# Attention scores from two products a block: rounded keys on both halves of the partitions, queries and their low part side by side

### What is the reference?

```python
h = rmsnorm(x, g_mix_pre) * (1.0 + scale_m) + shift_m
q, k, v, u = split(h @ w_in)             # q, k, v: 512 wide, 8 heads of 64
# per head, in blocks of 128 queries:
z = einsum('bhqd,bhkd->bhqk', qb, kb) / sqrt(64)
log1m = where(mask, -softplus(z), 0.0)   # mask: strictly earlier keys
after = cumsum(log1m, reverse=True) - log1m
w = where(mask, exp(log_sigmoid(z) + after), 0.0)
out = einsum('bhqk,bhkd->bhqd', w, vb)
```

### What does the change do?

`kh` gives way to two tiles, `kk_even` and `kk_odd`, one for each parity of the pair, 128 partitions by two heads by 512. For head e, slice e holds the rounded keys on the partitions 64e to 64e+63, as before, and a copy of them on the other 64. `qh` and `ql` give way to `qq_even` and `qq_odd`: slice e holds the high part of head e's queries on its own partitions and their low part on the other 64. `kl` stays.

The scores of a block are then two products: one of 128 rows (keys' high part, twice, with the queries' high and low parts), one of 64 rows (keys' low part with the queries' high part). Within a part all blocks take the first product, then all take the second.

ScalarE writes each high part of q and k in two instructions of 64 partitions, and after a wait for the rounded keys two more that copy them to the other partitions (semaphore `kk_ready`, for which `scores` waits). VectorE writes each low part in two instructions; for k it is a plain subtraction. The counts of `qkl_ready` double. For k0 the copies stand behind `h1_high` 6 and 7 and ahead of `late`.

```diff
+        def rows_of(e):
+            return slice(64 * e, 64 * e + 64)
+        def k_high(p, e, other=False):
+            return kk[p % 2][rows_of(1 - e if other else e), e, :]
+        def q_high(p, e):
+            return qq[p % 2][rows_of(e), e, :]
+        def q_low(p, e):
+            return qq[p % 2][rows_of(1 - e), e, :]
...
             def scores(h):
-                p, r = h // 2, slice(64 * (h % 2), 64 * (h % 2) + 64)
-                pe.wait_ge(qkl_ready, 2 if p == 0 else lows(nth("k", p)))
+                p, e = h // 2, h % 2
+                pe.wait_ge(kk_ready, p + 1)
+                pe.wait_ge(qkl_ready, 4 if p == 0 else 2 * lows(nth("k", p)))
...
                     for j, c in blocks:
-                        for i, (ks, qs) in enumerate(((kh, qh), (kh, ql), (kl, qh))):
-                            mm = pe.matmul(AXf[:, c:c + T - j * P], ks[r, p % 2, j * P:(j + 1) * P], qs[r, p % 2, j * P:T],
-                                           start=j != 3 and i == 0, stop=False, skip_group_check=True)
+                        pe.matmul(AXf[:, c:c + T - j * P], kk[p % 2][:, e, j * P:(j + 1) * P], qq[p % 2][:, e, j * P:T],
+                                  start=j != 3, stop=False, skip_group_check=True)
+                    for j, c in blocks:
+                        mm = pe.matmul(AXf[:, c:c + T - j * P], kl[rows_of(e), p % 2, j * P:(j + 1) * P],
+                                       qq[p % 2][rows_of(e), e, j * P:T], start=False, stop=False, skip_group_check=True)
...
             whole_q(0)
-            act.activation(kh[:, 0, :], PR[:, 1, :], ACT.Identity, bias=bias[:, 1:2]).then_inc(qkvu_ready, 1)
+            for e in range(2):
+                ins = act.activation(k_high(0, e), PR[rows_of(e), 1, :], ACT.Identity, bias=bias[rows_of(e), 1:2])
+            ins.then_inc(qkvu_ready, 1)
             h1_high(6)
             h1_high(7)
+            act.wait_ge(qkvu_ready, 1)
+            for e in range(2):
+                ins = act.activation(k_high(0, e, other=True), k_high(0, e), ACT.Copy)
+            ins.then_inc(kk_ready, 1)
...
-                    ins = act.activation(qh[:, p % 2, :], PR[:, u % 2, :], ACT.Copy, scale=0.125)
+                    for e in range(2):
+                        ins = act.activation(q_high(p, e), PR[rows_of(e), u % 2, :], ACT.Copy, scale=0.125)
                 elif kind == 1:
-                    ins = act.activation(kh[:, p % 2, :], in_bank(u), ACT.Copy)
+                    for e in range(2):
+                        ins = act.activation(k_high(p, e), in_bank(u)[rows_of(e), :], ACT.Copy)
...
                 ins.then_inc(qkvu_ready, 1)
+                if kind == 1:
+                    act.wait_ge(qkvu_ready, u + 1)
+                    for e in range(2):
+                        ins = act.activation(k_high(p, e, other=True), k_high(p, e), ACT.Copy)
+                    ins.then_inc(kk_ready, 1)
...
-                act.activation(qh[:, p, :], pw[:, p * T:(p + 1) * T], ACT.Copy).then_inc(qkvu_ready, 1)
+                for e in range(2):
+                    ins = act.activation(q_high(p, e), pw[rows_of(e), p * T:(p + 1) * T], ACT.Copy)
+                ins.then_inc(qkvu_ready, 1)
...
-                dve.tensor_tensor(ql[:, p, :], pw[:, p * T:(p + 1) * T], qh[:, p, :], ALU.subtract).then_inc(qkl_ready, 1)
+                for e in range(2):
+                    dve.tensor_tensor(q_low(p, e), pw[rows_of(e), p * T:(p + 1) * T], q_high(p, e), ALU.subtract).then_inc(
+                        qkl_ready, 1)
...
-                dst, src = (ql, qh) if kind == "q" else (kl, kh)
-                dve.scalar_tensor_tensor(dst[:, p % 2, :], in_bank(u), 0.125 if kind == "q" else 1.0, src[:, p % 2, :],
-                                         ALU.mult, ALU.subtract).then_inc(qkl_ready, 1)
+                for e in range(2):
+                    bank = in_bank(u)[rows_of(e), :]
+                    if kind == "q":
+                        ins = dve.scalar_tensor_tensor(q_low(p, e), bank, 0.125, q_high(p, e), ALU.mult, ALU.subtract)
+                    else:
+                        ins = dve.tensor_tensor(kl[rows_of(e), p % 2, :], bank, k_high(p, e), ALU.subtract)
+                    ins.then_inc(qkl_ready, 1)
```

More of the change, by code:

```diff
@@ L193, in hybrid_blocks @@
             ff2 = sb("ff2", [P, 2, T], F32, over)
+        with ExitStack() as over:
+            kk_odd = sb("kk_odd", [P, 2, T], F32R, over)
         abc_a = sb("abc_a", [P, 2, T])
@@ L236, in phase_a @@
             t.update(sph=a("sph", [P, NZ], F32R), spl=a("spl", [P, NZ], F32R))
[L237 removed]
+            t.update(qq_even=a("qq_even", [P, 2, T], F32R), kk_even=a("kk_even", [P, 2, T], F32R), vT=a("vT", [P, T]), vtok=a("vtok", [P, 2, NCH, P]),
                      pw=a("pw", [P, NZ]),
@@ L240, in phase_a @@
                      pooled=a("pooled", [P, T]), wp=a("wp", [P, 4, P]))
-            t.update(ql=a("ql", [P, 2, T], F32R), kl=a("kl", [P, 2, T], F32R),
+            t.update(qq_odd=a("qq_odd", [P, 2, T], F32R), kl=a("kl", [P, 2, T], F32R),
                      pw_odd=a("pw_odd", [P, NZ - T]), pfix=a("pfix", [P, 16]), shifts=a("shifts", [P, KT, 2], F32R), bias=a("bias", [P, 8]))
             return t.values()
-        (mix1, h1h, xn, h1l, mixh, mixl, cond, macc, att, late, az, sp_, sph, spl, qh, kh, vT, vtok, pw, padA, padB, padC, pooled, wp,
-         ql, kl, pw_odd, pfix, shifts, bias) = region(phase_a)
+        (mix1, h1h, xn, h1l, mixh, mixl, cond, macc, att, late, az, sp_, sph, spl, qq_even, kk_even, vT, vtok, pw, padA, padB, padC, pooled, wp,
+         qq_odd, kl, pw_odd, pfix, shifts, bias) = region(phase_a)
+        kk, qq = (kk_even, kk_odd), (qq_even, qq_odd)
         def phase_joint(a):
@@ L349, in hybrid_blocks @@
         qkvu_ready, vtr_done, vtok_ready = map(sem, ("qkvu_ready", "vtr_done", "vtok_ready"))
-        qkl_ready = sem("qkl_ready")
+        qkl_ready, kk_ready = map(sem, ("qkl_ready", "kk_ready"))
         late_ready, z_done, az_ready, e_ready, l_ready, sp_ready, sph_ready, spl_ready = map(
@@ L953, in in_unit @@
                 elif u < EARLY + 3:
-                    pe.wait_ge(qkl_ready, 2)
+                    pe.wait_ge(qkl_ready, 4)
                 else:
@@ L957, in in_unit @@
                     if QKVU[u - 2][0] in "qk":
-                        pe.wait_ge(qkl_ready, lows(u - 2))
+                        pe.wait_ge(qkl_ready, 2 * lows(u - 2))
                 if u == EARLY:
@@ L2234, in _ @@
             dve.wait_ge(qkvu_ready, 1)
-            dve.scalar_tensor_tensor(kl[:, 0, :], PR[:, 1, :], bias[:, 1:2], kh[:, 0, :], ALU.add,
-                                     ALU.subtract).then_inc(qkl_ready, 1)
+            for e in range(2):
+                dve.scalar_tensor_tensor(kl[rows_of(e), 0, :], PR[rows_of(e), 1, :], bias[rows_of(e), 1:2], k_high(0, e), ALU.add,
+                                         ALU.subtract).then_inc(qkl_ready, 1)
             columns(2)
```

### What does the profiler show before the change?

The page is one execution under the profiler, slowest core; times in us unless marked ns, Lnnn a source line. Parts: engine busy times, 40 slices in busy tenths (PEclk is TensorE's granted clock), DMA queues, the critical chain, the costliest instruction groups (busy, mean ns, idle before and its releaser), DMA issues.

```text
span 1655.0 us, 24390 instructions
## 1 busy us (share of the span) xinstructions
PE 1628.8 (98%) x9460; PEld 1399.6 (85%) x9460; DVE 1050.5 (63%) x1396; ACT 766.2 (46%) x1029; POOL 732.0 (44%) x540
## 2 busy tenths in 40 slices
PE   7999999999999999999999999999999999999997
PEld 4787899999988898888888887887888789999887
DVE  6777758999920065578778788775113699996102
ACT  4756455455543355334444546544223445544322
POOL 3342343333376635443543434445444443335663
PEclk9999999999999999999999999999999999999999
DMA  8565223333243333233332323223233323332432
GB/s 290 208 225 179 91 89 115 115 105 115 86 150 105 108 115 121 98 102 102 102 105 87 119 85 115 90 90 97 95 112 119 126 83 117 112 111 82 150 97 68
DMA packets 65127, 193.49 MB, mean 117 GB/s; under 512 B 5984, under 2 KB 8288, under 8 KB 64000
## 3 DMA queue, kind: packets, MB, share of 16 engines
q1 hardware_dynamic: 65024, 192.06, 35.3%
HBM read 183.59 MB, written 8.45 MB: 116 GB/s over the span
## 4 chain that ended last, share of the span: by engine, by line
PE 90%; DVE 7%; ACT 1%; issue 1%; DMA 1%; SPq 0%; DVEq 0%
PE PR L778 18%; PE PR L779 18%; PE PR L784 18%; PE PR L1182 4%; PE PR L1189 4%; PE PR L1184 4%; PE AX L1182 3%; PE AX L1189 3%; PE AX L1184 3%; PE PR L795 1%; PE PR L796 1%; PE PR L794 1%; PE AX L1003 1%; PE AX L1330 1%; PE AX L1334 1%
## 5 line engine op out<-in xcount | busy, mean ns | idle before, releaser
L703 POOL TENSOR_TENSOR wlo<-raw,whi 128x512 fp32r<-128x512 f32 (+1 forms) x456 | 605.8, 1354 | 631.3 <-ACT whi L1461 631.3
L1461 ACT ACTIVATE whi<-raw 128x1024 fp32r<-128x1024 f32 x216 | 225.9, 1052 | 150.0 <-PE PR L784 127.2
L778 PE MATMUL PR<-h3h,whi 128*128 128x512 f32 x608 | 245.5, 404 | 0.0
L779 PE MATMUL PR<-h3l,whi 128*128 128x512 f32 x608 | 240.4, 395 | 0.0
L722 POOL TENSOR_TENSOR wlo<-raw,whi 128x512 fp32r<-128x512 f32 x72 | 119.1, 1675 | 239.8 <-ACT whi L1719 239.8
L784 PE MATMUL PR<-h3h,wlo 128*128 128x512 f32 x608 | 154.2, 395 | 0.0
L1182 PE MATMUL PR<-ch,whi 128*128 128x256 f32 x560 | 136.0, 282 | 2.0 <-DVE gate L2509 1.2
L784 PEld LDWEIGHTS PR<-h3h,wlo 128*128 128x128 f32 x608 | 114.2, 188 | 27.6
L778 PEld LDWEIGHTS PR<-h3h,whi 128*128 128x128 f32 x608 | 114.3, 188 | 26.6 <-issue 1.2
L779 PEld LDWEIGHTS PR<-h3l,whi 128*128 128x128 f32 x608 | 114.4, 188 | 26.4 <-issue 1.0
L1184 PE MATMUL PR<-cl,whi 128*128 128x256 f32 x560 | 135.7, 281 | 0.0
(11 more groups left out here) (480 smaller groups left out, 3619.2 us busy)
## 6 DMA issues: line engine op xcount, KB each, us to landing
raw<-w SPq DMA_DIRECT2D x224, 512.0 KB, 3.4
cond<-wcond SPq DMA_DIRECT2D x48, 512.0 KB, 4.2
raw<-w SPq DMA_DIRECT2D x32, 384.0 KB, 3.2
raw<-w SPq DMA_DIRECT2D x32, 320.0 KB, 2.9
x_keep<-x SPq DMA_DIRECT2D x3, 2048.0 KB, 7.3
x<-x_keep SPq DMA_DIRECT2D x2, 2048.0 KB, 8.4
abc_a<-acum_rows SPq DMA_DIRECT2D x8, 512.0 KB, 3.9
abc_b<-acum_rows SPq DMA_DIRECT2D x8, 512.0 KB, 4.5
```

The source lines that it names most:

```text
L703: ins = pool.tensor_tensor(wlo[:, j, a:a + n], raw[:, j, a:a + n], whi[:, j, a:a + n], ALU.subtract)
L778: pe.matmul(bank, whi[:, j, w], part_of(oh, k0 + k), start=first and i == 0, stop=False)
L779: pe.matmul(bank, whi[:, j, w], part_of(ol, k0 + k), start=False, stop=False)
L1461: act.activation(whi[:, j, :], raw[:, j, :], ACT.Copy).then_inc(hi_ready, 1)
```

### How long did it take before?

| | us |
|---|---|
| median of 3 runs (1657.31 to 1659.21) | 1657.78 |
| profiled execution | 1656.84 |
| its span, first to last instruction | 1655.0 |
| TensorE busy | 1628.8 (98%) |
| VectorE busy | 1050.5 (63%) |
| ScalarE busy | 766.2 (46%) |
| GpSimd busy | 732.0 (44%) |

### Faster or slower?

The edit hardly moved the run time (+0.34%).

| | before | after |
|---|---|---|
| median, us (15 runs each) | 1657.09 | 1663.12 |
| lowest to highest | 1655.35 to 1660.76 | 1659.44 to 1665.66 |
| profiled execution; its span | 1656.84; 1655.0 | 1664.85; 1663.0 |
| TensorE busy | 1628.8 | 1630.6 |

The ratio is 1.0034, with a 95% interval of 1.0027 to 1.0041: slower, by some 5.6 us, where the forecast was +2.9.

A forecast was written before the change was run, and what follows sets the result against it. TensorE was taken to bound the kernel, nine tenths of the last chain. Start +4.5 and six heads -1.4 give +3.1, or +2.4 with a short mod unit; taken +2.9, 1660.7 us, range 1656.6 to 1663.2.

The forecast's parts named there:

- The gain a head: TensorE's scores: 0.58 from fewer columns plus 0.05 from short products less 0.40 for two more shape changes, 0.23 us.
- The wait at head 1's later keys: TensorE at head 1's later keys would wait 0.8 and 0.3 us for VectorE's sph and spl.
- The three stops: TensorE waits for h1's last low parts until 65.85, before head 0's later keys (1.4 and 0.3), before head 1's.
- A 64-row half costs as much as a whole: ScalarE's queue before head 0's first Abs: halves priced as wholes, 0.52, 0.47 or 0.57 us apart, +3.8 us in all.
- the meetings: TensorE's scores: each change between 128-row and 64-row products costs 0.20 us, two more a head, +0.40.
- the other two terms, 0.58 and 0.05: TensorE's scores, per head: 1280 fewer columns save 0.58 us, fewer short products with excess save 0.05.
- Rival A: Theory set up for the experiments: meetings of shapes cost more or less than 0.20, so the heads failed the forecast; no chance given.
- the rival of the free changes: TensorE's scores: added shape changes cost nothing, 2.4 us more gained, +0.5, 1658.3; chance 0.10.
- Rival C: TensorE's idle time at the start of attention brings its clock down: 1.6 us, +4.5, 1662.3; clock's chance 0.14.
- +4.5 and -1.4: TensorE is 4.5 us late behind head 1's later keys; heads 2 to 7 gain 0.23 each, -1.4 us.
- a mod unit that might be short: VectorE ahead of head 1's mask: if the long mod unit takes 1.3 us, the lateness is 3.8, not 4.5.
- each slower rival: Falling clock at attention's start, chance 0.14, and more stalls from mod units or copies, 0.08: each +4.5, 1662.3.

The follow-up runs named there:

- whole partitions: Changed kernel with ScalarE's half-partition instructions each covering all 128 partitions, in the same number, data placing left out: 1.0018, median 1660.26.
- k1's copies later: Changed kernel with k1's two copies moved in ScalarE's queue from ahead of head 0's first Abs to behind head 0's weights: 1.0025, median 1663.13.
- pair 0 in the old form: Changed kernel with the first pair's keys and queries written whole, without copies, and its scores as three 64-row products: 1.0020, median 1661.12.
- h1's low parts first: Changed kernel with h1's last two low parts ahead of q0's low part in VectorE's queue: 1.0033, median 1663.63.
- the last experiment: Kernel before the change with only head 6's last two mod units moved behind head 7's softplus: 1.0001, median 1656.92.
- the mod units later: Changed kernel with zeros beside low keys, old first pair, k1's copies behind head 0's weights, h1's low parts ahead, two mod units behind head 7's softplus: 0.9975.

### Why was the prediction right and wrong?

**Right: the mechanism and the sign.** The products gain a little per head, and ScalarE's queue ahead of head 0's first Abs takes more than they give. The gain a head was put at 0.23 and is 0.23 over the heads 3 to 7, 1.3 us from head 1's later keys to head 7's scores (1.4 predicted). The wait at head 1's later keys was put at 1.1 and took 0.8. The three stops stand where they were expected.

**Wrong: the price of a half.** The term that was mis-sized, at +3.8 for a measured +5.26, is "A 64-row half costs as much as a whole", with "0.52 apart from SBUF, 0.47 from PSUM" and 0.57 with a bias. The duration is as long, yes; the distance is not. The prediction took the distance from wholes, which overlap by 0.1 us, and halves that alternate between the partitions don't. By the rows from start to start: k0's rounding +0.82 (0.57 predicted), `h1_high` in front of the halves +0.14 (nothing), k0's copies +1.30 (1.04), q0 +0.18 (0.05: 0.52 less the idle 0.47), q1 +0.75 (0.52), k1's rounding +0.74 (0.47), k1's copies +1.30 (1.14). With 0.03 elsewhere that is +5.26 for +3.8, and head 1's scores start +5.0 late for +3.6. VectorE's halves, 0.72 for the 0.61 taken, are of the same kind, and head 0's scores start +2.8 late for +1.65, which the wait at the later keys hides. The kernel with whole partitions measures the predicted number, 3.7.

What breaks the overlap is not settled. `late`, whole, and the first half of q0 behind it, on partitions 0 to 63, still overlap (63.87 to 64.41); the whole `h1_high` and the copy behind it, which writes partitions 64 to 127, don't. That points to the change of partitions and not to the half, but no run has halves that stay on the same ones.

The step could have been read before: the old trace has a pair of 64-partition activations, which I had only by the mean of one (622 ns), and in its timeline the pair takes the sum of both.
```profile
680.04 1.26 ACT L1957 ACTIVATE eab<-abc_a 64x512 f32<-64x512 f32 x2
```
The Trainium skill, ScalarE: Activation LUTs, "What ACT_TABLE_LOAD costs", says that ACTIVATEs behind each other overlap by about 93 ns. For wholes the trace agrees (`late` is 0.64 long, its successor 0.54 behind); for halves that change partitions it doesn't (0.63 long, 0.64 to 0.65 apart), and the measurement decides.

**Nearly right: the meetings.** Predicted 0.20 us each, measured 0.16 (none against four), 0.17 (eight against four) and 0.18 (two against four). That the gain of a head is 0.23 in spite of it says that the other two terms, 0.58 and 0.05, were somewhat too large together: with two more changes at 0.17 they come to 0.57. Rival A, and the rival of the free changes, fall. The price agrees with the rule of the Trainium skill that the prediction quotes, a drain at a change of mode; the drain itself no row shows. Without any change of shape the heads gain 0.87.

**The clock, in part.** Rival C is not refuted. The profile of the changed kernel shows no fall behind its stops (1.00 granted from 66 to 84 us), but those of five of the six variants with the late start do, between 67 and 83 us (not the one without a change of shape). For k1's copies later, 66 to 84 us:
```profile
66.00:84.00 18.00, 17.84 (x73) 13.93 (x73) 10.59 (x17) 15.68 (x23) 11.51 (x8) 0.81 0.25 88
```
The three kernels with pair 0 in the old form show none there. What it costs differs: with h1's low parts first 2.2 us by head 1's scores, with two changes of shape nothing by head 0's later keys, since it falls into TensorE's wait. Such stretches come and go between executions in other places too (one at 110 us in the last experiment, where nothing waits). The 15 runs of the changed kernel had a mean granted clock of 0.991 to 0.997, and a line through them falls 0.76 us for each 0.001; at 0.996, which is also the mean of the 74 runs of the kernel before beside the variants, it gives 1662.05, 5.0 above the median before. The changed kernel's own mean is 0.9946. The six variants with the late start have means of 0.9932 to 0.9955, the three with pair 0 in the old form 0.9952 to 0.9968. So +4.6 is the attention, about 5 the change at an equal clock, and of the 5.6 to 6.0 measured up to one may be the clock, more often low after the stops. That last part is argued from these numbers and not shown by a run of its own.

**The sum.** The forecast had +4.5 and -1.4, and took off 0.2 for a mod unit that might be short: +2.9. Measured are +5.7, -1.3 and +0.1 behind head 7's scores. VectorE's mod unit at 81.13 took 2.18 us, so the short one didn't come. That the time lies in the range is in part luck: 1663.12 is above the forecast's own 1659.0 to 1662.2 and above the 1662.3 of each slower rival, and only the 0.9 added on that side takes it in. A loss that the forecast held too small to be told from none is 5.6 us, clear of the noise and twice the 2.9.

What isn't settled: how much of the loss in the median is the clock; whether the change has a part in the waits between 900 and 1400 us; what breaks the overlap of halves; and where on TensorE k1's copies later gain their 1.5 us by the ratio, since that profile fell into 6.8 us of a lower clock just there.

### What carries over to other kernels?

Splitting an instruction over the partitions didn't halve it here but cost more than a second whole one, since the two don't overlap; take the distance of a kind of instruction from a place where just that kind stands in a row, not its mean duration. Where operands of different height meet, zeros that fill the lower one can be worth more than the rows that they waste: here the same columns at 128 rows brought 0.87 us a head, at 64 rows 0.23. And a gain on the bounding engine lasts only until the next engine that is just in time for it: follow the lag to the end, and move that engine's work with it. Where two profiles are compared, first set aside what differs ahead of the edit: here 1.6 us of it were a stretch of lower clock that came or stayed away by execution.

### What was not expected of the hardware?

- Activations on 64 partitions with the next on the other 64 start 0.64 to 0.65 us apart (0.60 from PSUM), those on 128 of the same length 0.52; on VectorE it is 0.72 against 0.61. Twice the data took 0.26 us a pair less.
- A change between 128-row and 64-row products costs 0.16 to 0.18 us by the lag. Both directions have their part: at 94.67 and 95.09 the next product starts 0.42 and 0.43 us later, where 512 columns take 0.23.
- Behind sixteen one-column products and in or after a wait of 1.1 to 1.7 us the clock fell to half for 3.4 or 6.8 us, in each of the three profiles that have this wait; a stretch of 3.4 us costs 1.7. Where these products are followed without a wait, in the changed kernel and in the one with the mod units later, it stayed whole. After waits of 1.1 to 3.3 us without such products, at the start of attention, it fell in five profiles and stayed whole in the changed kernel's and two more.
